# The last expert pair added by one-hot products, with the row read no longer behind its write

### Which function is being tuned?

```python
def first_block(x, ...):
    ...
    xn = rmsnorm(h, norm_ffn_g[l]).reshape(B * S, D)
    y = hier_moe(xn, ...)
    h = h + y.reshape(B, S, D)
    return rmsnorm(h, final_norm_g)

def hier_moe(x2d, ...):
    ...
    weights = g_val * e_val / jnp.sum(e_val, axis=-1, keepdims=True)   # two per token
    combine = jnp.sum(one_hot(global_idx, N_EXPERTS) * weights[..., None], axis=1)
    for e in range(N_EXPERTS):
        h = jax.nn.silu(x2d @ w_gate[e]) * (x2d @ w_up[e])
        y = y + combine[:, e:e + 1] * (h @ w_down[e])
    return y

def second_block(x, ...):
    h = rms_norm(x, norm_gain[layer])
    proj = h @ w_in[layer]
    ...
```

### What does the change do?

The rows buffer is zeroed during an earlier stage and gets 128 spare rows. In the last round (a round gives each expert up to 64 tokens) the rows of pair 15 are written to the spare rows, in earlier rounds to their own, and the reads of the rows wait only for pairs 0 to 14. Pair 15 is added by TensorE instead: a matrix `sums_t` (rows of the pair x tokens) holds the choice weight where the row's token is the column's, and is multiplied with the pair's stored rows, 2 x 512 columns for each chunk; VectorE adds the result to `h` between the chunk's two row sums. For this the choice weights are computed ahead of the first expert, written to DRAM, and gathered by the pair's rows. The loads of the two weight units are issued when gate and up products of experts 30 and 31 are done, and their low parts are made on GpSimd, not on VectorE.

```diff
 # SyncE
+            sp.wait_ge(weighed, 6)
+            sp.dma_start(M["w_dram"]..., M["weight_rows"][:, :, :]).then_inc(w_out, 16)
             with sp.Fori(0, last) as rnd:
...
-                sp.wait_ge(y_r, rnd * NE + NE)
+                sp.wait_ge(gu, rnd * NE + NE - 1)
                 sp.sem_inc(seen_sp)
...
-            second.sync(sp, (places_free, last + 1))
+            second.load_early(sp)
+            sp.wait_ge(gu, last * NE)
+            sp.sem_inc(seen_sp)
+            second.load_second(sp)
+            for j in range(YB):
+                sp.wait_ge(y_out[j], last * (16 * len(range(j, NP - 1, YB))))
+                sp.sem_inc(seen_sp)
+            second.sync(sp, (y_last, last * 16))
 # GpSimd
+                        fetch_weight()
...
-                        write_rows(idx[:, j, 1:2], j)
+                        if j < NP - 1:
+                            write_rows(idx[:, j, 1:2], j)
+                        else:
+                            pool.wait_ge(placed15, rnd + 1)
+                            pool.sem_inc(seen)
+                            write_last()
...
+            second.split_weights(pool)
 # TensorE, behind the last expert
+            pe.wait_ge(set15, last)
+            pe.wait_ge(y_lo, last * NE + 2)
+            pe.wait_ge(y_hi, last * NE + 2)
...
+    def add_pair(self, pe, c):
+        first = 0 if c == 0 else self.EARLY
+        if c >= 2:
+            pe.wait_ge(self.pair_added, c)
+        for half in range(2):
+            m = pe.matmul(self.bank[first + half][:, :], self.to_tokens[:, c * P:(c + 1) * P], self.last_rows[:, half * 512:(half + 1) * 512],
+                          start=True, stop=True)
+        m.then_inc(self.pair_sum, 1)
...
+        self.add_pair(pe, 0)
+        self.add_pair(pe, 1)
         self.turn(pe, 0)
         for c in range(TT):
             for u in range(self.EARLY):
+                if c < 2 and u == 1:
+                    self.add_pair(pe, c + 2)
+                if c == 2 and u == 0:
+                    pe.wait_ge(self.pair_added, TT)
 # ScalarE
         square(0)
+        wts.split_high(act, 1)
...
-            if c == 0:
-                wts.split_high(act, 1)
 # VectorE
+            def spread_last_pair(rnd):
+                dve.wait_ge(w15_in, rnd * 16 + 16)
+                for c in range(TT):
+                    x = dve.tensor_scalar(sums_t[:, c * P:(c + 1) * P], count[:, :], tok15[:, c:c + 1], w15[:, 0:1], ALU.is_equal, ALU.mult)
+                x.then_inc(set15, 1)
...
+            choice_weights()
             with dve.Fori(0, rounds(dve)) as rnd:
...
+                place_last_pair(rnd)
...
+                    if e == NE - 1:
+                        spread_last_pair(rnd)
                     dve.wait_ge(h_turned, rnd * NE + e + 1)
                     dve.tensor_copy(hid[e % 2]..., h_bank[e % 2][:, 0:FC * CAP]).then_inc(hid_r, 1)
...
-            choice_weights()
             second.vector(dve)
...
-        wts.split_low(dve, 0)
...
+        def add_pair(c):
+            first = 0 if c == 0 else self.EARLY
+            if c == 0:
+                dve.wait_ge(self.added, 1)
+            dve.wait_ge(self.pair_sum, c + 1)
+            for half in range(2):
+                dst = self.h[:, c, half * 512:(half + 1) * 512]
+                x = dve.tensor_tensor(dst, bank[first + half][:, :], dst, ALU.add)
+            x.then_inc(self.pair_added, 1)
...
         add(0, 0)
+        add_pair(0)
         add(0, 1)
-        add(1, 0)
+        add_pair(1)
         weigh(0)
         scale(0)
+        add(1, 0)
+        low(0)
         add(1, 1)
-        low(0)
-        wts.split_low(dve, 1)
+        add_pair(2)
         for c in range(1, TT):
             weigh(c)
             scale(c)
...
+            if c + 2 < TT:
+                add_pair(c + 2)
```

More of the change, by code:

```diff
@@ L934, in scale, with rwkv_chunks @@
                                  in1=self.rs[:, i, :], op0=ALU.mult, op1=ALU.mult).then_inc(self.scaled, 1)
-def rwkv_chunks(nc, A, const, um, R, scratch, heads):
+def rwkv_chunks(nc, A, const, um, R, scratch, heads, y_dram, y_zeroed):
     G = 2 * TT
@@ L969, in rwkv_chunks @@
         norm = HeadNorm(s, const, heads, (2, 3))
-        g2_in = s.sem("lora_g_loaded")
+        g2_in, zero_made = s.sem("lora_g_loaded"), s.sem("zero_rows_made")
+        zero = s.sb("zero_rows", [P, D])
         ident, eye = const["ident"][:, :], const["eye"]
@@ L1002, in _ @@
                 sp.dma_start(R["g2"], A["rw_g2"][0]).then_inc(g2_in, 16)
+                sp.wait_ge(zero_made, 1)
+                for n in range(2 * S // P):
+                    sp.dma_start(y_dram[n * P:(n + 1) * P, :], zero[:, :]).then_inc(y_zeroed, 16)
                 sp.wait_ge(g2_in, 16)
+                sp.wait_ge(y_zeroed, 16 * (2 * S // P))
             @block.tensor
@@ L1150, in _ @@
                     pool.memset(u[p], 0.0).then_inc(zeroed, 1)
+                pool.memset(zero[:, :], 0.0).then_inc(zero_made, 1)
                 for n in range(2, LEVELS * (FT // 2)):
@@ L1612, in __init__ @@
         self.t32 = s.sb("t32", [P, 2, TT, NE])
-        self.most, self.rf = s.sb("most", [P, 1]), s.sb("rounds_float", [P, 1])
+        self.most = s.sb("most", [P, 1])
         self.t_bank, self.l_bank = s.ps("router_in_ps"), s.ps("logit_ps")
@@ L1784, in choose @@
         self.lists.store(dve, 0, self.t_bank)
-        step(dve.tensor_reduce(self.rf[:, :], self.steps[:, :], AX_X, ALU.add))
-        dve.tensor_copy(M["rounds"][:, 0:1], self.rf[:, :]).then_inc(M["counted"], 1)
+        step(dve.tensor_reduce(self.M["left"][:, :], self.steps[:, :], AX_X, ALU.add))
+        dve.tensor_copy(M["rounds"][:, 0:1], self.M["left"][:, :]).then_inc(M["counted"], 1)
         dve.wait_ge(M["counted"], 1)
@@ L1877, in experts @@
         factor = s.sb("pair_factors", [P, 2, 2])
+        w15, tok15, to15 = s.sb("last_pair_weight", [P, 1]), s.sb("last_pair_token", [P, TT]), M["last_row"]
+        dump, row15 = s.sb("unread_row", [P, 1]), s.sb("last_pair_row_float", [P, 1])
         at = s.sb("at_place", [P, 2 * TT, CAP], F16)
@@ L1886, in experts @@
         y = [y_pairs[j // 2][j % 2 * CAP:(j % 2 + 1) * CAP, :] for j in range(2 * YB)]
+        sums_t = s.sb("last_pair_to_tokens", [P, S])
+        count = s.sb("columns", [P, P], BF16)
         t_wide = s.ps("gathered_ps", KC * P)
@@ L1898, in experts @@
         seen, seen_sp, seen_pe = s.sem("waits_seen"), s.sem("slots_seen"), s.sem("gathers_seen")
+        y_last, w_out, w15_in, made15, placed15, set15 = (
+            s.sem(n) for n in ("last_pair_written", "choice_weights_stored", "last_pair_weight_in", "last_pair_constants", "last_pair_placed", "last_pair_to_tokens_set"))
+        steps15, last_free = s.sem("last_pair_steps"), s.sem("last_pair_free")
         rows = y_dram[0:2 * S, :].rearrange("(c p k) d -> p c k d", p=P, k=2)
         second = SecondProjection(s, A, const, h, T, M["weights"], [rows[:, c, :, :] for c in range(TT)],
-                                  g_bank + h_bank + y_bank, t_bank)
+                                  g_bank + h_bank + y_bank, t_bank, (y_pairs[(NP - 1) % YB], sums_t))
         last_home = max(range(HOME, NE, NBG))
@@ L1915, in sync @@
             last = rounds(sp)
+            sp.sem_inc(last_free)
+            sp.wait_ge(weighed, 6)
+            sp.dma_start(M["w_dram"].rearrange("(c p j) a -> p c (j a)", p=P, j=2), M["weight_rows"][:, :, :]).then_inc(w_out, 16)
             with sp.Fori(0, last) as rnd:
@@ L1926, in sync @@
                 sp.dma_start(h[:, :, :], M["h_dram"].rearrange("(c p) d -> p c d", p=P)[:, :, 0:D]).then_inc(h_back, 16)
-                sp.wait_ge(y_r, rnd * NE + NE)
+                sp.wait_ge(gu, rnd * NE + NE - 1)
                 sp.sem_inc(seen_sp)
                 with sp.If(rnd + 1 < last):
+                    sp.wait_ge(y_r, rnd * NE + NE)
                     sp.wait_ge(h_back, 16 * rnd + 16)
+                    sp.wait_ge(y_last, 16 * rnd + 16)
+                    sp.sem_inc(last_free)
                     for j in range(NBG):
@@ L1944, in write_rows, with write_last, fetch_weight @@
                                                oob_is_err=False).then_inc(y_out[i % YB], 16)
+            def write_last():
+                return pool.indirect_dma_start(out=y_dram, out_offset=bass.IndirectOffsetOnAxis(ap=to15[:, 0:1], axis=0),
+                                               in_=y_pairs[(NP - 1) % YB][:, :], in_offset=None, bounds_check=2 * S + P - 1,
+                                               oob_is_err=False).then_inc(y_last, 16)
+            def fetch_weight():
+                return pool.indirect_dma_start(out=w15[:, 0:1], out_offset=None, in_=M["w_dram"],
+                                               in_offset=bass.IndirectOffsetOnAxis(ap=idx[:, NP - 1, 1:2], axis=0),
+                                               bounds_check=2 * S - 1, oob_is_err=False).then_inc(w15_in, 16)
```

(80 more changed lines are left out.)

### What does the profiler show before the change?

How to read it: one execution, slowest core, us unless ns; L and a number is a source line. 1 busy time by engine, 2 the same in 40 slices (tenths; PEclk the granted TensorE clock), 3 DMA queues, 4 the chain that set the end, 5 groups by cost and what they waited for, 6 DMA issues and landing times. The chain is left out here.

```text
span 1325.5 us, 24503 instructions
## 1 busy us (share of the span) xinstructions
PE 1230.6 (93%) x10367; PEld 967.2 (73%) x10367; DVE 572.1 (43%) x1089; ACT 489.2 (37%) x870; POOL 156.0 (12%) x213
## 2 busy tenths in 40 slices
PE   5999999999989979998883899999999999999988
PEld 5787775599949855554442798888895678888888
DVE  3433563344355234333224633344438764553242
ACT  4324636703135311111112524555637654332230
POOL 5000003200001011111110001122200015300000
PEclk9999989999989989999896999999999999999999
DMA  4332100000084789999997166233207118222031
GB/s 160 116 101 78 32 1 0 9 4 4 4 318 165 284 324 414 419 416 420 419 369 257 36 176 134 89 96 95 82 14 96 65 38 283 65 64 95 1 112 48
DMA packets 93304, 195.64 MB, mean 148 GB/s; under 512 B 10318, under 2 KB 74412, under 8 KB 80268
## 3 DMA queue, kind: packets, MB, share of 16 engines
q1 hardware_dynamic: 87724, 183.51, 39.9%
q0 software_dynamic: 4896, 8.47, 1.8%
q10 hardware_dynamic: 576, 2.10, 0.4%
HBM read 186.73 MB, written 15.79 MB: 153 GB/s over the span
## 5 line engine op out<-in xcount | busy, mean ns | idle before, releaser
L1995 PE MATMUL hidden_ps<-w_gate,gathered_t 128*64 128x256 f32 x384 | 88.2, 383 | 0.8 <-DVE gathered_t L2073 0.8
L1995 PE MATMUL hidden_ps<-w_up,gathered_t 128*64 128x256 f32 x384 | 88.2, 383 | 0.0
L668 DVE TENSOR_TENSOR w_in_low<-w_in_raw,w_in_high 128x2048 fp32r<-128x2048 f32 x19 | 43.6, 2293 | 101.5 <-ACT w_in_high L660 101.5
L2928 PE MATMUL gate_ps<-block_in_high,gate_w_high 128*128 128x512 f32 x192 | 75.9, 395 | 1.0 <-PEq L2597 1.0
L2928 PE MATMUL gate_ps<-block_in_high,gate_w_low 128*128 128x512 f32 x192 | 75.0, 390 | 0.0
L2928 PE MATMUL gate_ps<-block_in_low,gate_w_high 128*128 128x512 f32 x192 | 74.9, 390 | 0.0
L1995 PEld LDWEIGHTS hidden_ps<-w_gate,gathered_t 128*64 128x64 f32 x384 | 50.7, 137 | 27.3 <-DVE gathered_t L2073 1.0
L2017 PE MATMUL expert_ps<-w_down,hidden 128*64 128x512 f32 x216 | 55.9, 640 | 13.1 <-issue 7.0
L2053 ACT ACTIVATE silu<-hidden_ps,pair_factors 64x256 f32<-64x256 f32 x32 | 15.0, 467 | 139.8 <-PE hidden_ps L1995 139.8
L607 PE MATMUL u_ps<-mixer_in_high,w_in_high 128*128 128x512 f32 x160 | 63.7, 398 | 1.7 <-DVE w_in_low L668 1.7
L2443 POOL TENSOR_TENSOR qk_sq_low<-y_a_b,qk_sq_high 128x512 fp32r<-128x512 f32 x29 | 37.6, 1295 | 230.7 <-ACT qk_sq_high L2429 230.7
(11 more groups left out here) (542 smaller groups left out, 3347.7 us busy)
## 6 DMA issues: line engine op xcount, KB each, us to landing
w_down<-exp_w_down_dram SPq DMA_DIRECT2D x27, 1024.0 KB, 28.4
w_gate<-exp_w_gate_dram SPq DMA_DIRECT2D x24, 1024.0 KB, 21.3
w_up<-exp_w_up_dram SPq DMA_DIRECT2D x24, 1024.0 KB, 25.7
w_in_raw<-w_in_dram SPq DMA_DIRECT2D x20, 1024.0 KB, 5.7
slot_scratch_and_keys<-w_in_dram SPq DMA_DIRECT2D x14, 1024.0 KB, 5.3
vb<-w_in_dram SPq DMA_DIRECT2D x6, 1024.0 KB, 5.7
gate_w_raw_odd<-w_in_dram SPq DMA_DIRECT2D x6, 1024.0 KB, 5.9
slot_scratch_and_keys<-exp_w_down_dram SPq DMA_DIRECT2D x5, 1024.0 KB, 28.7
```

What stands on the lines that cost most here:

```text
L668: dve.tensor_tensor(self.part[1][self.at(n)], self.shaped(n), self.part[0][self.at(n)], ALU.subtract).then_inc(self.low, 1)
L1995: x = pe.matmul(g_bank[e % 2][a * CAP:(a + 1) * CAP, 0:DE], xT[e % 2][:, k, :], w[:, k, :], start=(k == 0), stop=(k == KC - 1))
L2928: m = pe.matmul(bank[n % NBANK][:, :], wts.parts(unit, k, w)[a], hT[b][:, k, :], start=(k == 0 and a + b == 0), stop=(k == KC - 1 and a == 1))
```

### How fast was the old version?

| | |
|---|---|
| time, median of 3 runs | 1323.32 us (1319.13 to 1326.88) |
| the profiled execution | 1327.48 us, span 1325.5 us |
| PE busy | 1230.6 us (93%) |
| mean granted TensorE clock, whole span | 0.971 |
| PE busy, experts' end to projection (705 to 728 us) | 3.99 of 23.00 us, granted clock 0.51 |
| PE busy, the projection's first units (728 to 765 us) | 32.57 of 37.00 us, granted clock 0.95 |
| a GpSimd subtraction of 128x512, L2443 | 1295 ns |

### What happened to the run time?

Run time stayed within half a per cent, up by 0.42%.

The kernel after took 1327.85 us (median of 13 runs, 1324.84 to 1330.29) against 1321.62 us before (13 runs): a ratio of 1.0042, interval 1.0027 to 1.0057. It is slower by about 6 us.

What follows compares the result with a forecast made beforehand. The prediction took the kernel to be bound, where the change acts, by a chain TensorE waits for: 8.5 us gained, about 1 us lost in the projection, perhaps 0.5 us on small work, so about 7 us faster, 1316 us, range 1309 to 1323.

Steps and rivals of the forecast that it cites:

- TensorE's wait of 2.71 us for the second unit's low part: Among the projection's matmuls: this wait was to go, as GpSimd makes the low part early, against 3.8 us of added sums.
- the forecast gain: Between the last expert's store and TensorE's return: reading rows earlier was to let TensorE resume near 715.5 us, 8.5 us gained.
- the 8.5 us gain: After the experts: TensorE was to resume near 715.5 us instead of 724.01, the first row sum starting at 706.2 to 707.4.
- The pair sums: Four on TensorE, taken as 1.89 us each: two in its idle time, two, 3.8 us, among the projection's matmuls.
- the net loss in the projection: In the projection: two added sums, 3.8 us, less the vanished 2.71 us wait, put at about 1 us lost.
- The small work ahead of the experts: Choice weights and list arithmetic, with the one-hot columns ahead of the last hidden copy, were to cost perhaps 0.5 us more.
- The slower way that the prediction named: Preceding pair's write lands after 13.9 us, the read starts at 708.2: about 1325 us; chance of ending slower 0.08.

### Why was the prediction wrong?

The forecast was 1316 us, 7 us faster than the 1323.32 us of before; the kernel became 6.2 us slower (1321.62 to 1327.85 us over 13 runs each). Two steps failed above all: work moved to GpSimd held up VectorE, and the rows, though read earlier, did not come earlier.

**The main cause** of the loss is the weights' low part (the difference between a weight unit and its high part) made on GpSimd: with it put back on VectorE a kernel took 5.7 us less. The prediction said that TensorE's wait of 2.71 us for the second unit's low part goes, "as GpSimd now makes it early", and gave GpSimd's work no cost. It was neither early nor free. It waits for ScalarE's high part, and in the kernel after it ran from 717.92 to 722.42 us, just when VectorE came to the diagonal matrix that TensorE waits for: that step took 4.33 us instead of 0.29. With the high part made earlier the step was back at 0.29 us, but a row sum took 4.02 us instead of 1.28, and the kernel gained nothing (1328.3 us against 1319.2 us before). A row sum is VectorE's addition of one of a token's two result rows to the residual. With the low parts back on VectorE, in a kernel that also leaves out the store of the choice weights and so the last pair's share, no step was stretched, and the time fell from 1325.22 to 1319.48 us, that is from 0.26% above before to level with it (0.15% below, an interval that includes no change). Of these 5.7 us the stretched step accounts for 4.05 and a row sum held up beside GpSimd's first subtraction (1.96 us instead of 1.28) for 0.7; the rest is within what the medians can be off.

The Trainium skill, "SBUF — State Buffer", section "SBUF: two separate sides", states that VectorE and GpSimd share a pair of ports under an exclusive lock: a VectorE operation in a two-port mode, or one with two SBUF inputs against a GpSimd operation that reads SBUF, holds out the other for a whole instruction, whichever starts first. The traces agree in what they can show: row sums that came 0.8 us and more into a GpSimd subtraction ended about 1.1 us after it, and the subtraction that found a row sum running took 1.0 us longer; the mode of the diagonal step no trace shows.

**The read standing behind the loads** took most of the forecast gain. The prediction let the rows be read when the write of the pair before the last had landed, and had them arrive 4.9 us after the read's issue, as before the change. The first half held: the read was issued at 700.09 us, against 701.3 to 702.5 forecast. But the first chunk landed 10.7 us after its issue. Two weight units of 1 MB and the final gain, issued from 688.0 to 697.0 us, were under way ahead of it on the same queue and landed at 703.2, 707.3 and, the gain, 704.5 us; the DMA engines were busy from the read to its landing, at 394 GB/s. From the last expert's store to the first row sum there were 9.7 us where some 4.6 were reckoned, 5.1 us of the 8.5 us gain. Counted from the first gathered tile, the first row sum came at 231.2 us, against 230.7 in an ordinary execution of before. The Trainium skill, "DMA: Bandwidth & Descriptors", section "Queues, rings and completion order", says that on each DMA engine descriptors of a queue are taken in their order; the landings here agree.

The trace of before already showed that the 4.9 us belonged to an empty queue: the loads ahead of the first read had landed by 709.7 us, the read was issued at 710.1. The four chunk reads and the second weight unit were then issued within 2.2 us and landed 4.8, 7.4, 9.4, 11.3 and 13.9 us after their issue, in the order of issue. That the loads moved forward cause the delay is read from these landings and was not tested alone: no kernel with the second unit's load back behind the first chunk was measured. An estimate from the landings is that it would bring the first chunk 2.8 us sooner (707.3 - 704.5). The kernel with neither the store nor GpSimd's subtraction kept a gap of 10.0 us, and with it ended only level with before.

**The pair sums**, the last pair's one-hot products on TensorE, were sized rightly, 1.88 to 1.96 us each, but the net loss in the projection was 3.8 us, not about 1. Two sums of 1.88 us lie there. The wait that should pay for them was 1.74 us in an ordinary execution of before, not 2.71, and new waits came: VectorE now stands 2.70 us for the third chunk's pair sum before it can weigh the second chunk, whose diagonal matrix comes late, and again for the fourth chunk's ahead of weighing the third. TensorE waits 1.47 us for each of the two matrices, where it waited 0 and 0.87. 3.76 - 1.74 + 1.47 + 0.60 is 4.1. No run took the pair sums out, so what they cost alone is read from the traces and not shown.

**The small work ahead of the experts** was put at 0.5 us together with the one-hot columns, which alone took 1.11 us ahead of VectorE's last copy of an expert's hidden values and raised TensorE's wait there from 0.60 to 1.85 us. The store of the choice weights was not priced at all: in the 10 us after the first gathered tile the kernel moved 1.95 MB instead of 3.46, and without the store 3.30. Fetching the weights late, so that GpSimd no longer waits for the store, left it at 2.04 MB and the time at 1327.83 us. Leaving the store out brought the ratio to before from 1.0042 to 1.0026. That its cost is about 3 us is likely and not settled: the intervals of these ratios overlap. The traces speak for it: in the four changed kernels with the store the first row sum came 230.4 to 231.4 us after the first gathered tile, in the two without it after 228.2 and 228.5.

The slower way that the prediction named, a late landing of the preceding pair's write, did not happen: that write landed in 6.9 us. Its 13.9 us were no write's landing, moreover: the view takes writes and reads together, and 13.9 us is the read of the fourth chunk of rows, behind the others in the queue. The 16 writes before landed in 6.0 to 9.0 us.

### What carries over to other kernels?

Work moved to an idle engine is not free if that engine shares something with the one on the critical path: before moving an elementwise operation to GpSimd, look at which VectorE steps will run beside it, and reckon that one whose large operands all lie in SBUF (the engines' on-chip memory) may wait for the whole of it. Here reordering only moved the collision to another step.

A transfer's time from issue to landing belongs to what is queued ahead of it. If the same change moves large loads in front of the transfer that one waits for, its old landing time is no longer a term of the sum.

Before the waits of a single profile enter a sum, see whether that execution is near the kernel's median; the one here was 6 us above it, and a wait read from it as 2.71 us was 1.74 in another.

Before the longest landing of a view becomes the bad case of a write, see whether it is a write's: writes and reads of one tensor can stand in one line.

### What did the runs show of the hardware?

- Large VectorE steps with SBUF operands alone stood still for the rest of a GpSimd subtraction of 128x2048: the diagonal step took 4.33 us for 0.29, a row sum up to 4.78 us for 1.28. Additions of 128x512 with one input in PSUM kept their time beside it (1.29 us for two), and so did a reciprocal of 128x1 (0.16 us).
- The same subtraction takes 4.5 us on GpSimd and 2.28 on VectorE.
- A store of only 4 KB, in 512 pieces of 8 bytes, landed in 9.7 us, and for 4 us of them the DMA engines moved 16 GB/s, busy for 0.17 of the time, where the kernel before moved 291.
- Transfers of 1 MB issued on one queue within 2.2 us landed 4.8, 7.4, 9.4, 11.3 and 13.9 us after their issue, in the order of issue.

The Trainium skill, "DMA: Bandwidth & Descriptors", section "Specifications", asks for 512 B at least in a transfer for the full rate. The trace agrees that 8 bytes are costly: 4 KB took 9.7 us to land.
